# The place of the value products among the turned tiles in a forgetting attention

**Profile.** How to read it: one execution, slowest core, us unless ns; L and a number is a source line. 1 busy time by engine, 2 the same in 40 slices (tenths; PEclk the granted TensorE clock), 3 DMA queues, 4 the chain that set the end, 5 groups by cost and what they waited for, 6 DMA issues and landing times. The chain is left out here.

```text
span 1923.2 us, 25334 instructions
## 1 busy us (share of the span) xinstructions
PE 1881.0 (98%) x9240; PEld 1545.9 (80%) x9240; DVE 1184.5 (62%) x1720; ACT 758.4 (39%) x1389; POOL 842.9 (44%) x629
## 2 busy tenths in 40 slices
PE   7999999999999999999999999999999999999998
PEld 6878888888888877777788887877888888888886
DVE  6876666665777792455515567577453445358778
ACT  5632232222444442555513554244333233334445
POOL 1587777774000011222211242489887788700003
PEclk9999999999999999999999999999999999999999
DMA  9246656654976310311112112622422333168662
GB/s 346 76 142 188 202 176 203 187 169 135 350 261 193 122 40 22 133 45 45 67 33 72 55 43 93 216 98 89 132 103 90 103 117 109 39 262 324 207 193 92
DMA packets 211946, 267.93 MB, mean 139 GB/s; under 512 B 14558, under 2 KB 125426, under 8 KB 211314
## 3 DMA queue, kind: packets, MB, share of 16 engines
q1 hardware_dynamic: 211826, 266.34, 41.4%
HBM read 211.16 MB, written 53.03 MB: 137 GB/s over the span
## 5 line engine op out<-in xcount | busy, mean ns | idle before, releaser
L470 POOL TENSOR_TENSOR ffn_ring_b<-ffn_raw_in,ffn_ring_b 128x512 fp32r<-128x512 f32 x146 | 207.3, 1427 | 113.0 <-ACT ffn_ring_b L465 113.0
L1127 PE MATMUL bank<-ffn_w_hi,ffn_a_hi 128*128 128x512 f32 x616 | 240.2, 390 | 1.3 <-DVE ffn_w_lo L1093 1.2
L1129 PE MATMUL bank<-ffn_w_hi,ffn_a_lo 128*128 128x512 f32 x616 | 239.7, 389 | 0.0
L1128 PE MATMUL bank<-ffn_w_lo,ffn_a_hi 128*128 128x512 f32 x616 | 239.7, 389 | 0.0
L111 POOL TENSOR_SCALAR rms<-rms 128x1 f32<-128x1 f32 x20 | 9.4, 470 | 435.6 <-ACT ffn_junk L103 421.6
L465 ACT CAST ffn_ring_b<-ffn_raw_in 128x512 fp32r<-128x512 f32 x150 | 92.5, 621 | 217.6 <-PE bank L1652 210.8
L1082 ACT CAST ffn_a_hi<-ffn_a_stage 128x512 fp32r<-128x512 f32 x154 | 95.6, 621 | 199.0 <-PE bank L1129 194.2
L470 POOL TENSOR_TENSOR ffn_ring_a_lo<-ffn_raw_in,ffn_ring_a_hi 128x512 fp32r<-128x512 f32 x106 | 146.1, 1390 | 55.5 <-ACT ffn_ring_a_hi L465 53.4
L1441 DVE TENSOR_TENSOR ffn_u<-bank,ffn_u 128x512 f32<-128x512 f32 x106 | 72.9, 688 | 126.4 <-PE bank L1652 126.1
L1093 DVE TENSOR_TENSOR ffn_a_lo<-ffn_a_stage,ffn_a_hi 128x512 fp32r<-128x512 f32 x154 | 106.2, 690 | 68.5 <-ACT ffn_a_hi L1082 68.3
L1127 PEld LDWEIGHTS bank<-ffn_w_hi,ffn_a_hi 128*128 128x128 f32 x616 | 115.6, 188 | 26.9 <-DVE ffn_w_lo L1093 2.0
(11 more groups left out here) (416 smaller groups left out, 4725.3 us busy)
## 6 DMA issues: line engine op xcount, KB each, us to landing
ffn_raw_in<-in_w_ffn_in SPq DMA_DIRECT2D x84, 512.0 KB, 5.8
ffn_a_stage<-hidden SPq DMA_DIRECT2D x154, 256.0 KB, 3.2
ffn_w_stage<-in_w_ffn_out SPq DMA_DIRECT2D x132, 256.0 KB, 3.1
ada_rest<-in_w_ada SPq DMA_DIRECT2D x64, 448.0 KB, 4.0
hidden<-ffn_u SPq DMA_DIRECT2D x87, 256.0 KB, 2.0
hidden<-ffn_g SPq DMA_DIRECT2D x66, 256.0 KB, 2.0
mx_raw_w<-in_w_mix_in SPq DMA_DIRECT2D x28, 512.0 KB, 4.4
xres<-in_x SPq DMA_DIRECT2D x16, 512.0 KB, 8.5
```

The source lines that it names most:

```text
L470: pool.tensor_tensor(self.lo(q), self.source(b, m), self.hi(q).bitcast(F32), ALU.subtract)\
L1127: pe.matmul(dst, a_hi, w_hi, start=first, stop=False, skip_group_check=True)
L1128: pe.matmul(dst, a_hi, w_lo, start=False, stop=False, skip_group_check=True)
L1129: return pe.matmul(dst, a_lo, w_hi, start=False, stop=True, skip_group_check=True)
```

**Old kernel.**

| what | before |
|---|---|
| time, median of 3 runs | 1922.04 us (1921.72 to 1925.91) |
| the profiled execution's own time | 1924.92 us |
| its span | 1923.2 us |
| TensorE products busy | 1881.0 us (98%) |
| TensorE weight loads busy | 1545.9 us (80%) |
| VectorE busy | 1184.5 us (62%) |
| ScalarE busy | 758.4 us (39%) |
| granted TensorE clock | 0.996 of full speed |

**Computes.**

```python
def forgetting_attention(q, k, v, log_f):
    cum = jnp.cumsum(log_f, axis=-1)
    def block(args):                       # one block of 128 queries
        q_i, c_i, pos_i = args
        logits = jnp.einsum('bhqd,bhkd->bhqk', q_i, k).astype(jnp.float32) * scale
        logits = logits + c_i[..., :, None] - cum[..., None, :]
        logits = jnp.where(pos_i[:, None] >= kpos[None, :], logits, -jnp.inf)
        p = jax.nn.softmax(logits, axis=-1)
        return jnp.einsum('bhqk,bhkd->bhqd', p.astype(v.dtype), v)
    out = lax.map(block, (qb, cb, qpos))
```

**Modification.** In steps 2 to 5 of TensorE's list the value products and the turned reciprocals of block q - 2 stand ahead of both turns of block q - 1, where they stood between them. Steps 6 and 7 had this order already, and step 1, which has no value products, stays as it was.

```diff
                 for q in range(1, NS):
                     scores(p, q, first)
-                    if q in (6, 7):
+                    if q == 1:
+                        turn_prob(p, 0, first)
+                        project_q0(p, first, range(KD - 2, KD))
+                    else:
                         values(p, q - 2, first)
                         turn_rinv(p, q - 2)
                         turn_prob(p, 2 * q - 2, first)
-                    else:
-                        turn_prob(p, 2 * q - 2, first)
-                        if q == 1:
-                            project_q0(p, first, range(KD - 2, KD))
-                        else:
-                            values(p, q - 2, first)
-                            turn_rinv(p, q - 2)
                     turn_prob(p, 2 * q - 1, first)
```

**After the run.** Run time went up by 0.60%.

The kernel after takes 1936.77 us (median of 6 runs, 1932.24 to 1937.77) against 1924.74 us (6 runs, 1921.72 to 1927.21) of the kernel before: a ratio of 1.0060 with a 95% interval of 1.0048 to 1.0071, slower.

What follows compares the result with a forecast made beforehand. The prediction took TensorE to bound the kernel where the change acts. A pair costs 3 x 0.85 - 0.17 = 2.4 us and four pairs 9.5 us more, giving 1931.5 us, with a range of 1927 to 1937 us.

Steps and rivals of the forecast that it cites:

- The sum: Attention, four pairs of heads: each costs 3 x 0.85 - 0.17 = 2.4 us more, together 9.5 us.
- about 0.75 us later behind the first turn: Steps 2 to 4: the second turn waits for copies out of banks 4 and 5; TensorE goes on 0.75 us later.
- 0.1 us added for the next value products: Steps 2 to 4: ScalarE's exponential and copies behind the late copy delay the next step's value products, 0.1 us per step.
- The reason given: Blocks wider than 512 keys: both tiles use banks 4 and 5, so the second turn waits for the copies, 0.75 us.
- the chain behind the copy: ScalarE's next exponential (0.84 us), small copy and second tile's copy before the next value products; 0.1 us added per step.
- The step that failed: Step 5 of each pair: tiles alternate between banks, nothing waits, and one change of operands (0.17 us) goes away.
- The way to the other side: Value products fill 0.37 us idle ahead of first turn, copies hidden: 6 us back, 1916 us; chance 0.04 for over 0.2% faster.

**Why the prediction was right, and where it was off.**

The main cause, as measured: with the value products ahead of both turns nothing of TensorE's own work covers what must happen between the first tile's turn and the work that follows it. Two chains of about the same length start at the first turn. One is the copy out of the shared banks, which the second turn waits for; the other runs through VectorE (copy, second logits, reciprocals, second copy) and ScalarE (copy, exponential, second copy) to the next scores and value products. Side by side they cost 0.81 us in each of 12 steps, and either alone costs nearly as much. With half of the value products put back between the turns, cut by keys, the attention took 190.4 us instead of 198.3 us (188.6 us before). With a bank of its own for the second tile alone it took 198.0 us, with the other chain freed alone (a fourth buffer for probabilities, and the second logits and second copies moved forward on VectorE's and ScalarE's lists) 197.7 us, with both 190.7 us. What is left there is mostly a rest of the bank's wait: the loads of the second turn are still idle for 0.45 and 0.32 us in steps 2 and 3 of the second pair, where 0.17 us had been, and these steps take 0.27 and 0.17 us more than before. The old order with both freed was not run.

- Slower, at 1931.5 us in a range of 1927 to 1937 us: the kernel took 1936.77 us, inside by 0.23 us, and in this there is luck. The forecast stood on 1922.04 us, the median of three runs, where six give 1924.74 us; that is 2.7 of the 5.3 us by which the point was missed. The sum forecast 9.5 us more in the attention, and it took 9.8 us more (198.3 against 188.6 us). The medians differ by 12.0 us. In the two profiled executions the remaining 2 us lie outside the attention: 3.2 us before it starts, of which 1.6 us come in a stretch with a granted clock of 0.96 against 0.98 and the cause of the rest stays open, and 1.2 us back after it, with a granted clock of 0.98 against 0.97 between 1150 and 1250 us.
- By the forecast TensorE goes on about 0.75 us later behind the first turn, in steps 2 to 4, as the second turn waits for the copies: its loads were idle for 0.93 to 0.95 us where 0.17 us had been ahead of the value products, a difference of 0.76 to 0.78 us. With 0.1 us added for the next value products the forecast was 0.85 us for a step; the 12 steps took 0.81 us each (9.74 us).
- The reason given, that both tiles of a block use the same two banks, was one half of it. The prediction took the chain behind the copy for ScalarE's alone, at 0.1 us, and left out VectorE's second logits, which wait for the first turn too, and its reciprocals ahead of the second copy. Beside the bank's wait this chain cost little: in the second pair the loads behind the scores of steps 2 to 4 were idle for 0.27, 0.13 and 0.54 us, where 0.29, 0.13 and 0.37 us had been. With most of that wait gone the loads of the next scores were idle for 0.58, 0.86 and 0.51 us instead of 0.17 to 0.25 us, and the time stayed. So the number of the sum came out, but taking away the wait that it named would have brought next to nothing back.
- The step that failed: in step 5, where the tiles alternate between banks, nothing would wait, and each of four pairs would give back 0.17 us. Three pairs gave back 0.17 to 0.20 us. In the last pair no projection stands behind the turns, and steps 5 and 6 took 0.64 us more, waiting for logits and copies and not for banks 4 and 5. The new order in step 5 alone left the attention at 188.6 us and the kernel at a ratio of 1.0003 (0.9992 to 1.0014). Of this miss of 0.8 us some 0.5 us were made up by steps 2 to 4, forecast at 10.2 us and measured at 9.74 us: that the total fits so well is in part chance.
- The way to the other side took the idle 0.37 us ahead of the first turn, in one step before, for a wait for exponentials that the value products would fill. It was not: the exponentials of that tile had ended at 848.27 us, and the loads begin at 850.33 us. In the kernel with both chains freed, where value products stand in this place, their loads were idle for 0.37 us as well. So there was nothing there to fill, and the copies of the first tile were not hidden.

**What to carry to other kernels.**

When an engine's work is put in another order, look for what the moved piece covered: here the time between a product and the first use of what other engines make of it. A wait that the trace names need not be the only bound: if a second chain of the same length starts at the same place, taking the first away brings nothing back, and only the run without both shows what the order costs. Between the turns of two tiles 0.85 us of other loads was enough in the step shown; all of it (1.5 us) was not needed. Where a wait hangs on several semaphores, compare the ends of all its sources: the row named ScalarE's copy where VectorE's ended 0.40 us later.

**What the runs showed of the hardware.**

Value products of two heads that write different halves of the partitions run side by side when they are issued in turn: 32 instructions took 1.97 us in turn, and 16 of one head alone 1.96 us. Splitting them by head instead of by key made the attention 20 us longer than before (208.5 us).

The weight loads are idle for 0.17 us where the work goes from the value products (weights of 128 x 64) to the turned reciprocals (128 x 128) and from the turns to the scores (64 x 128), where nothing longer is waited for (from the scores to the turns or the value products the least is 0.13 us), and show no idle time between the turned reciprocals and the turns, both 128 x 128. The Trainium skill, "TensorEngine Tiling (Array Packing)", section "Key Properties", says that a change of the tiling mode drains TensorE; the trace agrees with it, with these idle times at the changes of shape and none between equal shapes.
